# Dense value tiles of one key in ten buffers, the second gate build from slot 54, and the dense sums added beside the last slot

## What was changed

The dense tiles hold one key and lie in ten buffers: eight in the ring, and two in the free space of `kdup` and `PR`. The second gate build goes with slots 54 to 85. The adds of the dense sums come after slot 126, ahead of the last slot, and the first block's norm after the last slot; ScalarE takes both square roots behind all its squares.

```diff
-SHARED = {1: (24, SLOTS), 3: (24, SLOTS), 5: (8, SLOTS), 7: (40, 72)}
+SHARED = {1: (24, SLOTS), 3: (24, SLOTS), 5: (8, SLOTS), 7: (54, 86)}
-TILE_KEYS = 2
-TILES = NKEY // TILE_KEYS
-TBUFS = RING // TILE_KEYS
-ADD_AT, NORM_AT = 112, 116
+TBUFS = 10
...
             k = m % TBUFS
-            return ring[:, k * TILE_KEYS:(k + 1) * TILE_KEYS, GCOLS:D]
+            if k < RING:
+                return ring[:, k, GCOLS:D]
+            return (kdup[:, 0:DCOLS], PR[:, 8192:8192 + DCOLS])[k - RING]
...
-            for m in range(TILES):
+            for m in range(NKEY):
                 if m >= TBUFS:
                     sp.wait_ge(dense_used, m - TBUFS + 1)
-                sp.dma_start(tail(m), peer_v1_tiles[m].rearrange("p (s n) -> p s n", s=TILE_KEYS)
-                             ).then_inc(dense_loaded[m % TBUFS], 16)
+                sp.dma_start(tail(m), peer_v1_tiles[m]).then_inc(dense_loaded[m % TBUFS], 16)
...
             act.wait_ge(dense_added, 1)
-            squares(8)
+            nc.scalar.activation(H[:, 0, :], X[:, 0, :], ACT.Square, accum_out=stat[:, 0, 0:1]).then_inc(sq_done, 1)
...
-            act.wait_ge(var_ready, 10)
-            nc.scalar.activation(stat[:, 3, 1:2], stat[:, 2, 1:2], ACT.Sqrt).then_inc(root_ready, 1)
+            for b in range(NB):
+                act.wait_ge(var_ready, 9 + b)
+                nc.scalar.activation(stat[:, 3, b:b + 1], stat[:, 2, b:b + 1], ACT.Sqrt).then_inc(root_ready, 1)
...
-                    if n == ADD_AT:
-                        for b in range(NB):
-                            add_dense(b)
-                    if n == NORM_AT:
-                        norm(8)
+                for b in range(NB):
+                    add_dense(b)
                 last_weigh(7)
+                norm(8)
```

More of the change, by code:

```diff
@@ L79 @@
 HALF = NKEY // 2
-TILE_KEYS = 2
-TILES = NKEY // TILE_KEYS
-TBUFS = RING // TILE_KEYS
-DENSE_PARTS = [(0, 512, (0, 0), (1, 0)), (512, 128, (2, 0), (5, 0))]
+TBUFS = 10
+DENSE_PARTS = [(0, 512, (0, 1)), (512, 128, (2, 5))]
 HOT_BANKS = (3, 4)
-ADD_AT, NORM_AT = 112, 116
 XBANKS = (1, 2, 3)
@@ L331, in gates_at @@
             return t[:, at - first, :]
-        def dense_sum(b, width, to):
-            return bank(to[b][0])[:, to[b][1]:to[b][1] + width]
         def tail(m):
             k = m % TBUFS
-            return ring[:, k * TILE_KEYS:(k + 1) * TILE_KEYS, GCOLS:D]
+            if k < RING:
+                return ring[:, k, GCOLS:D]
+            return (kdup[:, 0:DCOLS], PR[:, 8192:8192 + DCOLS])[k - RING]
         x_loaded, gain_loaded, small_loaded = sem("x_loaded"), sem("gain_loaded"), sem("small_loaded")
@@ L807, in put_hot @@
                 if j >= 2 * BATCHES:
-                    act.wait_ge(dense_used, TILES // 2)
+                    act.wait_ge(dense_used, HALF)
                 src = bank(HOT_BANKS[j % 2], w=TOKENS * width).rearrange("p (t i) -> p i t", t=TOKENS)
@@ L1260, in dense @@
                     pe.wait_ge(dense_loaded[m % TBUFS], 16 * (m // TBUFS + 1))
-                    rows = tail(m)
-                    for s in range(TILE_KEYS):
-                        i1 = TILE_KEYS * m + s
-                        for b in range(NB):
-                            for at, width, *to in DENSE_PARTS:
-                                last = nc.tensor.matmul(dense_sum(b, width, to), gates_at(b, i1), rows[:, s, at:at + width],
-                                                        start=(i1 == 0), stop=(i1 == NKEY - 1))
+                    for b in range(NB):
+                        for at, width, banks in DENSE_PARTS:
+                            last = nc.tensor.matmul(bank(banks[b], w=width), gates_at(b, m), tail(m)[:, at:at + width],
+                                                    start=(m == 0), stop=(m == NKEY - 1))
                     last.then_inc(dense_used, 1)
@@ L1466, in _ @@
             pe.wait_ge(hot_put, 2 * BATCHES)
-            dense(0, TILES // 2)
+            dense(0, HALF)
             pe.wait_ge(merged, 3)
@@ L1472, in _ @@
             pe.wait_ge(hot_put, 3 * BATCHES)
-            dense(TILES // 2, TILES)
+            dense(HALF, NKEY)
             pe.wait_ge(merged, 4)
@@ L1808, in add_dense @@
             def add_dense(b):
-                dve.wait_ge(dense_used, TILES)
-                for at, width, *to in DENSE_PARTS:
+                dve.wait_ge(dense_used, NKEY)
+                for at, width, banks in DENSE_PARTS:
                     cols = X[:, b, GCOLS + at:GCOLS + at + width]
-                    last = V.tensor_tensor(cols, dense_sum(b, width, to), cols, ALU.add)
+                    last = V.tensor_tensor(cols, bank(banks[b], w=width), cols, ALU.add)
                 last.then_inc(dense_added, 1)
@@ L2097 @@
     v = np.asarray(inputs["peer_v1"])
-    tiles = v[:, GCOLS:].reshape(TILES, TILE_KEYS, NKEY, DCOLS).transpose(0, 2, 1, 3)
-    given = dict(inputs, peer_v1=v[:, 0:GCOLS], peer_v1_tiles=tiles.reshape(TILES, NKEY, TILE_KEYS * DCOLS))
+    given = dict(inputs, peer_v1=v[:, 0:GCOLS], peer_v1_tiles=v[:, GCOLS:].reshape(NKEY, NKEY, DCOLS))
     for name in NAMES:
```

## The computation

```python
q = (xb @ w_q).reshape(BLOCK, PEER_HEADS, 2, PEER_HALF)
s = jnp.einsum('thcd,hcnd->thcn', q, sub_keys)
...
eidx = jnp.take_along_axis(cand_i.reshape(BLOCK, PEER_HEADS, -1), best_j, axis=-1)
g = jax.nn.softmax(best_s, axis=-1)
ue = u[eidx]
ve = v[eidx]
act = jax.nn.gelu(jnp.einsum('thkd,td->thk', ue, xb), approximate=False)
return jnp.einsum('thk,thkd->td', (g * act), ve)
```

## The kernel as it stood

| | us |
|---|---|
| median of three runs | 3234.02 (3232.22 to 3235.88) |
| the profiled execution | 3236.16 |
| its span | 3234.4 |
| VectorE busy | 2294.0 (71%) |
| TensorE busy | 2087.5 (65%) |
| GpSimd busy | 1719.0 (53%) |
| mean DMA rate over the span | 395 GB/s |

### Its profile

The page is one execution under the profiler, slowest core; times in us unless marked ns, Lnnn a source line. Parts: engine busy times, 40 slices in busy tenths (PEclk is TensorE's granted clock), DMA queues, the critical chain, the costliest instruction groups (busy, mean ns, idle before and its releaser), DMA issues.

```text
span 3234.4 us, 23488 instructions
## 1 busy us (share of the span) xinstructions
PE 2087.5 (65%) x7273; PEld 1146.4 (35%) x7273; DVE 2294.0 (71%) x2925; ACT 612.4 (19%) x1768; POOL 1719.0 (53%) x1045
## 2 busy tenths in 40 slices
PE   8997787562777652646477663657674310799995
PEld 5957243121222321323122232423333310555653
DVE  1219956578777779676977579766998999972954
ACT  1110121000111111110011101110228940601500
POOL 0204543257665647444666536543778888561661
PEclk9998999886899876878799986779896555899998
DMA  9679999999999999999999999999999999997994
GB/s 332 244 269 410 416 419 420 421 422 421 422 421 420 414 421 413 421 411 422 415 421 421 421 412 411 421 421 418 375 416 421 421 421 422 392 396 281 365 409 174
DMA packets 233240, 1277.20 MB, mean 395 GB/s; under 512 B 24544, under 2 KB 24608, under 8 KB 120992
## 3 DMA queue, kind: packets, MB, share of 16 engines
q0 software_dynamic: 147728, 990.97, 74.7%
q1 hardware_dynamic: 85392, 284.76, 22.6%
HBM read 1273.55 MB, written 2.10 MB: 394 GB/s over the span
## 4 chain that ended last, share of the span: by engine, by line
DMA 25%; issue 24%; POOL 22%; PE 21%; DVE 7%; ACT 1%; POOLq 0%; DVEq 0%; SPq 0%; PEldq 0%; ACTq 0%
POOL ring L639 22%; DMA ring<-in_peer_v,eidx 9%; DMA ring<-in_peer_u,eidx 8%; PE ps L1266 5%; PE ps L1235 4%; DVE X L1768 4%; DMA ring<-in_peer_v_tiles 4%; PE ps L1035 3%; PE ps L1019 3%; DMA HT<-in_peer_wq 2%; PE ps L1172 2%; DMA PR<-in_w_in 2%; PE ps L1253 2%; DMA ring<-in_w_in 1%; DVE kdup L1758 1%
## 5 line engine op out<-in xcount | busy, mean ns | idle before, releaser
L1758 DVE CUSTOM_DVE_ANT_0 kdup<-ring,H 128x2048 bf16<-128x2048 f32 x512 | 1173.5, 2292 | 306.8 <-DMA ring<-in_peer_u,eidx 294.1
L639 POOL DMA_INDIRECT ring<-in_peer_u,eidx x512 | 917.8, 1793 | 796.6 <-DVE dots L1758 601.9
L639 POOL DMA_INDIRECT ring<-in_peer_v,eidx x512 | 778.1, 1520 | 553.7 <-PE ps L1235 196.9
L1768 DVE SCALAR_TENSOR_TENSOR X<-ring,wgt,X 128x1024 f32<-128x1024 f32 (+3 forms) x384 | 515.6, 1343 | 191.0 <-DMA ring<-in_peer_v,eidx 179.5
L1235 PE MATMUL ps<-ring,KT 128*128 128x512 f32 (+1 forms) x1024 | 409.0, 523 | 206.5 <-DMA ring<-in_peer_v,eidx 163.1
L1235 PEld LDWEIGHTS ps<-ring,KT 128*128 128x128 f32 x1024 | 177.6, 193 | 428.0 <-issue 312.6
L1235 PE MATMUL ps<-ring,A 128*128 128x512 f32 x416 | 203.3, 611 | 64.5 <-ACT A L766 32.8
L1768 DVE SCALAR_TENSOR_TENSOR X<-ring,gate,X 128x1408 f32<-128x1408 f32 (+1 forms) x127 | 192.5, 1516 | 59.8 <-DMA ring<-in_peer_v,eidx 58.6
L1253 PE MATMUL ps<-gain 128*128 128x64 f32 (+1 forms) x768 | 132.0, 329 | 114.7 <-ACT gain L785 114.7
L766 ACT ACTIVATE KT<-ident,wgt 128x128 f32<-128x128 f32 x224 | 89.0, 401 | 440.2 <-PE ps L1235 440.1
L1253 PEld LDWEIGHTS ps<-gain 128*128 128x128 f32 x768 | 120.6, 240 | 124.4 <-ACT gain L785 124.4
(11 more groups left out here) (362 smaller groups left out, 2698.2 us busy)
## 6 DMA issues: line engine op xcount, KB each, us to landing
ring<-in_peer_v_tiles SPq DMA_DIRECT2D x64, 640.0 KB, 13.6
ring<-in_w_in SPq DMA_DIRECT2D x17, 2048.0 KB, 12.8
PR<-in_peer_wq SPq DMA_DIRECT2D x30, 1024.0 KB, 16.1
PR<-in_w_out SPq DMA_DIRECT2D x24, 1024.0 KB, 13.6
PR<-in_w_in SPq DMA_DIRECT2D x24, 768.0 KB, 14.2
ring<-in_w_out SPq DMA_DIRECT2D x8, 2048.0 KB, 9.6
A<-in_peer_wq SPq DMA_DIRECT2D x15, 1024.0 KB, 16.1
A<-in_w_out SPq DMA_DIRECT2D x12, 1024.0 KB, 12.6
```

The source lines that it names most:

```text
L639: pool.indirect_dma_start(ring[:, n % RING, 0:columns(phase)], None, table, bass.IndirectOffsetOnAxis(eidx[:, b, n:n + 1], 0)).then_inc(la ...
L1758: V.tensor_tensor_reduce(out=junk, in0=ring[:, s % RING, :], in1=H[:, b, :], scale=1.0, scalar=0.0, op0=ALU.mult, op1=ALU.add, accum_out=t ...
L1768: V.scalar_tensor_tensor(out=acc, in0=ring[:, n % RING, 0:cols], scalar=weights[:, n:n + 1], in1=acc, op0=ALU.mult, op1=ALU.add).then_inc( ...
```

## Measured

Change in run time: -0.94%.

The changed kernel takes 3204.09 us (median; 3202.22 to 3206.13) against 3234.95 us (3232.22 to 3236.26) of the kernel before, timed again beside it: 30.9 us less, ratio 0.9906, 95% interval 0.9889 to 0.9923. The prediction said 3200 us, 3194 to 3207.

The account below looks back on a forecast made before the run. TensorE was taken as the bound, running two gate builds and two dense halves almost without a break. Buffers 12 us (late gathers deducted) plus tail 22 us made 34 us off 3234: 3200 us, range 3194 to 3207.

Parts of the forecast that it names:

- The tail: Behind the last dense matmul: fourteen slot sums (24 us) leave, 17.8 us remain of 39.9, a gain of 22 us.
- The fourteen slots before the second build: VectorE's third batch, idle 49.11 us: fourteen more slots at 2.6 us fit, to about 2966, ahead of TensorE.
- an allowance of 1 us for late gathers: At slot 54: gathers that reach it late take 1 us off the 10 to 16 us gain.
- The buffers: Dense loads in both halves: ten one-key buffers hold five old tiles' worth, release half a tile at a time; 10 to 16 us.
- some 7 us a half: Dense halves: gain from the added stock alone, if the two queues share by packets and the rate stays.
- whether depth or packets set the share: Dense queue beside gathers: if depth, both losses go, nearly 18 us; if packets, only added stock helps, some 7 us a half.
- The way to slower: Dense queue: twice as many half-sized loads at 0.25 us each, 128 of them, add 32 us: 3244 us; chance of slower 0.015.

## Looking back

### Why the prediction was nearly right, and where it missed

The time fell from 3234.95 to 3204.09 us, and the main cause is the place of the dense adds. Moved behind slot 126 alone, in the kernel before, they made it 3213.97 us against 3233.85, 19.9 us of the 30.9; put back after slot 112 in the changed kernel, they made it 3224.57 us. Before, VectorE stood 51.80 us at slot 112, waiting for the last dense matmul with fifteen slots still to sum, though their rows could be gathered and summed while TensorE worked. After the move fourteen of them are summed in that time, all by about 3142 us, and only the last slot stands behind the dense sums. The time behind the last dense matmul falls from 39.9 to 17.3 us. The ten buffers are worth the other 10 us, and the later slot of the second gate build nothing.

- **The tail.** Forecast: fourteen slot sums, 24 us, leave the end, some 2 us come in with the roots, 17.8 us remain, a gain of 22 us. Measured: 17.3 us remain, a gain of 22.6. The 1.28 us table load ahead of the root, beside slot sums before, did move onto the path: VectorE idles 2.58 us for that root, about 1.05 us until ScalarE's squares end, 1.28 us of the load, and the root itself. The Trainium skill, "ScalarE: Activation LUTs", section "What ACT_TABLE_LOAD costs", gives about 1283 ns for the load itself, and the trace agrees with 1.28 us; the drain that the section adds to it shows as no gap here, where the load begins 0.01 us after the last record of the squares ends, and the root 0.02 us after the load.
- **The fourteen slots before the second build.** Forecast: they fit into VectorE's idle 49.11 us and slot 54 is reached about 2966 us, ahead of TensorE, with an allowance of 1 us for late gathers. Measured: it was summed at 2962.40 and nothing waited for it. But the slot of the build earned no time: the changed kernel with the build back at slot 40 took 3205.06 us. The two dense halves add up to 289.35 us with slot 54 and to 289.8 us with slot 40. The stretch in which gathers run beside dense loads costs TensorE about as much in one half as in the other here; the move only shifted some 5 us from the second half to the first.
- **The buffers: the step that failed.** The prediction counted 10 to 16 us from ten buffers, 12 in the sum, with some 7 us a half even where the two queues share by packets; no row stood behind the 7. The second half did gain 7.2 us, but the first gained nothing (148.2 and 148.15 us), so this term came to 7.2 us, or 7.5 with the first half's 0.35 us earlier start, which is within the scatter of such starts. Part by part: with the late adds alone the halves took 148.9 and 151.0 us, because gathers of the late slots ran beside the dense loads of the second half for longer (2.6 us). With the later build as well they took 152.9 and 146.5 us: gathers that before stopped near 2930 us now ran to the end of the first half, 4.0 us more there and 4.5 less in the second. The ten buffers then took off 4.7 and 5.3 us, and not 7 each. So the term was sized too high, and the two costs beside it had no price: the prediction named the gathers in the first half without one, and did not name the 2.6 us. That the second half gained just about the forecast 7 us is luck (5.3 + 4.5 - 2.6), and the total came out inside the range although this step missed.
- **Why depth did not end the starvation.** The prediction left open whether depth or packets set the share. The traces answer: in the same 45 us of the first half (2885 to 2930) the gather queue and the dense queue moved 2478 and 2476 packets before, 2526 and 2527 after. A dense row has 2560 bytes and a gathered one 5632, so the dense loads get 133 GB/s, 128 after, and TensorE wants 150. More buffers only make the starvation begin later, after 34 keys in place of 16 in the first half and 18 in the second. With each dense row loaded as two halves of 1280 bytes the counts were equal again (2957 and 2957), the dense rate fell to 75 GB/s and the kernel took 3264.51 us in its one execution. In that run SyncE's issues also stood on the path, at 1.9 us each in place of 0.33, so what one issue costs by itself is not separated there; the equal counts are what speaks for turns by packet. The Trainium skill, "DMA: Bandwidth & Descriptors", section "Queues, rings and completion order", says that each DMA engine takes turns among the queues that have work, a packet at a time, and puts a packet at some 9 to 17 descriptors. The turns show here. A turn is not all that a load has on one engine: a two-key load has 272 packets in the trace, 17 an engine, and a gather 144, 9 an engine, and by such turns the counts before would stand 17 to 9, where they stand 1 to 1. How many packets of the trace make a turn the counts do not tell.
- **The way to slower.** The fear was that twice as many loads cost the dense queue 0.25 us each, 32 us in all. A cost is there and it is smaller: 16 short packets come with each load, 288 for two keys where there were 272, and a starved key takes 2.55 us where it took 2.46. That is about 0.1 us a key, in the starved stretches alone.

### What to carry to other kernels

An engine should not stand, as VectorE did here, at a wait for the last product of another engine while it holds work that needs nothing from it: put the wait as late as the order of the work allows, and price what then remains behind it, table loads included. More buffers for loads that share the DMA engines with gathers bought a stock here and not a rate: work out how long the stock lasts against the time in which both queues are busy, and look at the packet counts of the queues, since here the share went by the bytes per packet. A stage moved into an idle stretch earns time only if the resource that was short is idle there too.

### What the runs showed of the hardware

The evenness of the turns was not expected: in three kernels with dense packets of 2560 and 1280 bytes the two queues' counts differed by at most 2 in 2476 to 2957 over 45 us, while the total rate stayed at 405 to 409 GB/s. So a row's width in a load is a lever on the rate of that load against others: 128 GB/s with 2560 bytes and 75 with 1280, the latter in one execution. Beside the gathers an issue of SyncE is not always short: 0.33 us in the change, about 1.9 us with twice as many loads. The price of a load in packets was new too: 64 loads more are 1,024 packets more, 16 each, and they lowered the dense rate under contention from 133 to 128 GB/s.
